# Lead-in of a four-layer streaming encoder: x tiles issued first with a semaphore each, input casts on VectorE, the gate round trip ahead of later x

### What is the reference?

```python
D_MODEL = 1024; BATCH = 8; SEQ = 2048; DEPTH = 4; CHUNK = 64   # D_FF = 4096

def hybrid_mixer(x, w_in, b_gate, w_conv, hn_g, w_pool, pool_scale, w_out):
    u = x @ w_in                                   # q, k, v, gates, output gate o, pooling columns p
    qk = silu(causal_conv(u[..., OFF_Q:OFF_V], w_conv))
    ...
    h = mlstm_chunkwise(q, k, v, i_pre, f_pre)     # needs the gates u[..., OFF_G:OFF_O] + b_gate
    ...                                            # layer norm of each head
    y_m = sigmoid(u[..., OFF_O:OFF_P]) * h
    y_p = multiscale_pool(u[..., OFF_P:D_IN], w_pool, pool_scale)
    return concatenate([y_m, y_p], -1) @ w_out

for l in range(DEPTH):
    mix = hybrid_mixer(x, ...)
    x = layer_norm(ALPHA * x + mix, ln1_g[l], ln1_b[l])
    x = layer_norm(ALPHA * x + square(relu(x @ w_ff1[l])) @ w_ff2[l], ln2_g[l], ln2_b[l])
```

### What was edited?

SyncE issues the four x tiles of the first segment before the small parameters, and each x tile has a semaphore of its own. GpSimd issues the first two mixer tiles (o and q) ahead of making the constants and the three first tiles of the other ring (k, p, v) and the pooling weights right after. The casts of x move from ScalarE to VectorE; in the first segment they alternate between two buffers. The x tiles of segment 1 are issued after the gate round trip, those of segments 2 and 3 after the first and the fifth output projection group of segment 0. The transposes of the parameters move to just before the first gate projection. The first layer-norm rows follow the x tiles of segment 1. The scheduler's model gets the same order, with a few priorities and lags altered.

```diff
 def work(L):
-            p.put("SP", k, 0.6, at("fill", 0, 0, {1: 3, 2: 5, 3: 6}[s], "Q") if s else None)
+            p.put("SP", k, 0.45, {0: None, 1: ("gate", 0, 0, 0, "SP"), 2: ("outp", 0, 0, 0, "PE"), 3: ("outp", 0, 0, 4, "PE")}[s])
             k = ("cast0", 0, s, c)
-            p.put("ACT", k, 1.06, ("x", 0, s, 3, "Q"), back("tr0", 0, n, 1, "PE"))
+            d = 2 if s == 0 else 1
+            p.put("DVE", k, 0.65, ("x", 0, s, c, "Q"), ("tr0", 0, (n - d) // 4, (n - d) % 4, "PE") if n >= d else None)
...
-                p.put("SP", ("rows", 0, 0, r), 0.8, lna_last)
+                p.put("SP", ("rows", 0, 0, r), 0.8, lna_last or ("x", 0, 1, 3, "SP"))
 def schedule(L):
-    p.part[("fm", 0, 0, 1, "POOL")][3].append(("x", 0, 0, 3, "Q"))
-    prio = {"f1": 5, "f2": 4, "lna1": 3, ...
+    prio = {"fm": 0, "ff": 0, "fwp": 0, "f1": 5, "f2": 4, "lna1": 3, ...
-            lag = (... 0.0 if e == e2 and e != "Q" else 2.2 if e == "Q" else ...)
+            lag = (... 0.0 if e == e2 else 2.2 if e == "Q" else ...)
-                    k = min(now, key=lambda k: (ready[k],))
+                    k = min(now, key=lambda k: (k[0] != "x" or k[2] > 0, ready[k]))
 def build(depth=4):
-        x_landed = [sem(f"x_landed{i}") for i in range(NSEG)]
+        x_landed = [sem(f"x_landed{i}") for i in range(NSEG * 4)]
         def pool_program():
             fill_gw(0)
+            fill_m(0)
+            fill_m(1)
             e.memset(ONESR[:], 1.0).then_inc(consts_made, 1)
...
+            for n in range(FRING):
+                fill_f(n)
+            fill_wp(0)
             q.wait_ge(consts_made, 27)
...
-                    if i == 1:
-                        q.wait_ge(x_landed[0], 64)
         def sp_program():
+            for t in range(4):
+                load_x(t)
             e.dma_start(out=PRMS[0:4 * L, 0, :], ...)
...
-                if kind == "x":
-                    if s and i == 0:
-                        landed(q, 0, "k" if s == 1 else "v")
-                    t = s * 4 + i
-                    e.dma_start(out=XF[:, t, :], in_=x_d[t * 128:(t + 1) * 128, :]).then_inc(x_landed[s], 16)
+                if kind == "x" and s:
+                    if s > 1:
+                        done(q, "outp", 0, 0, 0 if s == 2 else 4)
+                    load_x(s * 4 + i)
         def pe_program():
-            q.wait_ge(prm_landed, 16 * 4)
-            e.transpose(out=PS[2][:, 0:8 * L], ...)     # parameter transposes, five in all
+                if kind == "gate" and g == 0:
+                    q.wait_ge(prm_landed, 16 * 4)
+                    bank((2, 0), params_made, 3)
+                    e.transpose(out=PS[2][:, 0:8 * L], ...)
         def act_program():
-                if kind == "cast0":
-                    q.wait_ge(x_landed[s], 16 * 4)
-                    e.activation(out=XH[1][:, :], in_=XF[:, n, :], func=AF.Identity).then_inc(act_xh[0], 1)
         def dve_program():
+                if kind == "cast0":
+                    n = s * 4 + i
+                    d = 2 if s == 0 else 1
+                    q.wait_ge(x_landed[n], 16)
+                    if n >= d:
+                        done(q, "tr0", 0, (n - d) // 4, (n - d) % 4)
+                    e.tensor_copy(out=XH[0 if n < 4 and n % 2 == 0 else 1][:, :], in_=XF[:, n, :]).then_inc(xh_made[0], 1)
+                    continue
```

More of the change, by code:

```diff
@@ L110, in work @@
             k = ("x", 0, s, c)
-            p.put("SP", k, 0.6, at("fill", 0, 0, {1: 3, 2: 5, 3: 6}[s], "Q") if s else None)
+            p.put("SP", k, 0.45, {0: None, 1: ("gate", 0, 0, 0, "SP"), 2: ("outp", 0, 0, 0, "PE"), 3: ("outp", 0, 0, 4, "PE")}[s])
             p.put("Q", k, 2.4, k + ("SP",))
             k = ("cast0", 0, s, c)
-            p.put("ACT", k, 1.06, ("x", 0, s, 3, "Q"), back("tr0", 0, n, 1, "PE"))
+            d = 2 if s == 0 else 1
+            p.put("DVE", k, 0.65, ("x", 0, s, c, "Q"), ("tr0", 0, (n - d) // 4, (n - d) % 4, "PE") if n >= d else None)
             k = ("tr0", 0, s, c)
-            p.pe("tr0", k, 8, 1, 2, ("cast0", 0, s, c, "ACT"), size=128)
+            p.pe("tr0", k, 8, 1, 2, ("cast0", 0, s, c, "DVE"), size=128)
             p.put("ACT", k, 1.03, k + ("PE",), frees="bank")
@@ L133, in work @@
         if s == 0:
-            p.put("DVE", k, 0.1, before("gt3", 0, "DVE"))
+            p.put("DVE", k, 0.1 if g else 0.6, before("gt3", 0, "DVE") if g else k + ("PE",))
         k = K("gt0")
@@ L173, in conv @@
             k = K("uh", u)
-            p.put("POOL", k, 1.6, before("conv", 1, "PE") if u == 0 else K("conv", 0) + ("PE",), before("us", u, "POOL"), before("outp", 7, "PE") if u else None)
+            p.put("POOL", k, 1.6, None if g else ("gate", 0, 0, 0, "DVE"), before("conv", 1, "PE") if u == 0 else K("conv", 0) + ("PE",), before("us", u, "POOL"), before("outp", 7, "PE") if u else None)
             p.put("POOL", K("us", u), 0.3, K("proj", 4 * u + 3) + ("ACT",), k + ("POOL",))
@@ L213, in work @@
             k = K("outp", i)
-            res = (("cast0", 0, s, i % 4, "ACT"),) if l == 0 else (("lna2", l - 1, s, i % 4, "ACT"), ("lna2", l - 1, s, i % 4, "DVE"))
+            res = (("cast0", 0, s, i % 4, "DVE"),) if l == 0 else (("lna2", l - 1, s, i % 4, "ACT"), ("lna2", l - 1, s, i % 4, "DVE"))
             p.pe("big", k, 8, 1, 8, K("ht", i % 4) + ("DVE",), K("pmap", 3) + ("ACT",), *res)
@@ L307, in schedule @@
         key = ("ff", 0, 0, n)
-        old = f_list[n - FRING][2] + ("PE",) if n >= FRING else None
+        old = f_list[n - FRING][2] + ("PE",) if n >= FRING else ("fm", 0, 0, 1, "POOL")
         p.put("POOL", key, 0.95, old)
@@ L348, in schedule @@
             class_of[st[0]] = line
-    prio = {"f1": 5, "f2": 4, "lna1": 3, "lna2": 3, "lns1": 2, "lns2": 2, "tr1": 2, "tr2": 2, "cast0": 2, "tr0": 2}
+    prio = {"fm": 0, "ff": 0, "fwp": 0, "f1": 5, "f2": 4, "lna1": 3, "lna2": 3, "lns1": 2, "lns2": 2, "tr1": 2, "tr2": 2, "cast0": 2, "tr0": 2}
     phase, ahead = {}, []
@@ L396, in finish @@
             e2 = p.part[k][0]
-            lag = (FROM_PE if e == "PE" and e2 != "PE" else 0.0 if e == e2 and e != "Q" else 2.2 if e == "Q" else TO_PE if e2 == "PE" else HOP)
+            lag = (FROM_PE if e == "PE" and e2 != "PE" else 0.0 if e == e2 else 2.2 if e == "Q" else TO_PE if e2 == "PE" else HOP)
             if e == e2 == "PE":
@@ L678, in build @@
         dve_ap = {w: sem(f"dve_ap{w}") for w in (1, 2)}
-        act_xh = {w: sem(f"act_xh{w}") for w in (0, 1, 2)}
+        xh_made = {0: sem("dve_xh0"), 1: sem("act_xh1"), 2: sem("act_xh2")}
         act_xb = {w: sem(f"act_xb{w}") for w in (0, 1, 2)}
@@ L737, in fill_wp, with fill_m, fill_f @@
                 e.dma_start(out=WP[0][:, :, :], in_=w_pool_d[l].rearrange("g c d -> c g d")).then_inc(wp_landed, 16)
+            def fill_m(i):
+                e.dma_start(out=MR[i % MRING][:, :, :], in_=tile_of(*m_list[i][:2])).then_inc(m_landed[i % MRING], 16)
+            def fill_f(i):
+                e.dma_start(out=FR[i % FRING][:, :, :], in_=tile_of(*f_list[i][:2])).then_inc(f_landed[i % FRING], 16)
             fill_gw(0)
+            fill_m(0)
+            fill_m(1)
             e.memset(ONESR[:], 1.0).then_inc(consts_made, 1)
@@ L755, in pool_program @@
                 g = l * 4 + s
-                if kind == "fm":
-                    if i == 1:
-                        q.wait_ge(x_landed[0], 64)
[L759 to L765, removed]
+                if kind == "fm" and i >= MRING:
+                    done(q, *m_list[i - MRING][2])
+                    fill_m(i)
+                elif kind == "ff" and i >= FRING:
+                    done(q, *f_list[i - FRING][2])
+                    fill_f(i)
                 elif kind == "fgw":
@@ L768, in pool_program @@
                     fill_gw(l)
-                elif kind == "fwp":
-                    if l:
-                        done(q, "pmap", l - 1, 3, 3)
+                elif kind == "fwp" and l:
+                    done(q, "pmap", l - 1, 3, 3)
                     fill_wp(l)
@@ L824, in sp_program, with load_x @@
             q, e = Queue(nc.sync), nc.sync
+            def load_x(t):
+                e.dma_start(out=XF[:, t, :], in_=x_d[t * 128:(t + 1) * 128, :]).then_inc(x_landed[t], 16)
+            for t in range(4):
+                load_x(t)
             e.dma_start(out=PRMS[0:4 * L, 0, :], in_=hn_g_d.rearrange("l (h c) -> (l h) c", c=128)).then_inc(prm_landed, 16)
@@ L890, in pe_program @@
                 tok = slice(s * SEG, (s + 1) * SEG)
+                if kind == "gate" and g == 0:
+                    q.wait_ge(prm_landed, 16 * 4)
+                    bank((2, 0), params_made, 3)
+                    e.transpose(out=PS[2][:, 0:8 * L], in_=PRMS[0:8 * L, 0, :], identity=IDENTF[0:8 * L, 0:8 * L])
+                    for c in range(4):
+                        ins = e.transpose(out=PS[2][:, 128 + c * 8 * L:128 + (c + 1) * 8 * L], in_=PRMC[0:8 * L, c:512:4], identity=IDENTF[0:8 * L, 0:8 * L])
+                    ins.then_inc(params_made, 1)
```

(35 more changed lines are left out.)

### What does the profiler show before the change?

The page is one execution under the profiler, slowest core; times in us unless marked ns, Lnnn a source line. Parts: engine busy times, 40 slices in busy tenths (PEclk is TensorE's granted clock), DMA queues, the critical chain, the costliest instruction groups (busy, mean ns, idle before and its releaser), DMA issues.

```text
span 2970.4 us, 50182 instructions; the slowest of 8 cores (2942.8 to 2970.4 us)
## 1 busy us (share of the span) xinstructions
PE 2824.2 (95%) x16693; PEld 1358.4 (46%) x16693; DVE 1681.2 (57%) x3994; ACT 1105.6 (37%) x1776; POOL 495.6 (17%) x711
## 2 busy tenths in 40 slices
PE   3699999999999999999999999999999999999996
PEld 1344444444444444444444444444444444444442
DVE  0546664756377473764636655466655746378336
ACT  1553535443424444343433433325343353422111
POOL 1212222211111111211111121211111111111001
PEclk8899999999999999999999999999999999999998
DMA  9489998976665665757666566675665576656552
GB/s 197 77 121 133 147 138 122 142 113 95 97 94 86 100 101 86 103 76 118 96 91 104 86 97 89 93 109 94 92 101 86 87 116 97 94 78 129 85 81 76
DMA packets 283411, 306.42 MB, mean 103 GB/s; under 512 B 12120, under 2 KB 274808, under 8 KB 283160
## 3 DMA queue, kind: packets, MB, share of 16 engines
q0 software_dynamic: 272512, 269.04, 62.2%
q1 hardware_dynamic: 10648, 34.17, 4.2%
HBM read 563.56 MB, written 8.65 MB: 193 GB/s over the span
## 4 chain that ended last, share of the span: by engine, by line
PE 83%; DMA 7%; DVE 5%; issue 3%; ACT 2%; POOL 0%; SPq 0%; DVEq 0%; ACTq 0%; POOLq 0%
PE PS L1032 28%; PE PS L1023 25%; PE PS L913 13%; PE PS L1006 7%; PE PS L961 4%; DMA FR<-w_ff 3%; DMA gscr<-WS 2%; DMA FR<-w_in 1%; PE PS L1015 1%; PE PS L947 1%; DVE LST L1350 1%; DMA GF<-gscr 1%; DVE XF L1365 1%; PE PS L896 1%; PE PS L936 1%
## 5 line engine op out<-in xcount | busy, mean ns | idle before, releaser
L1032 PE MATMUL PS<-FR,H 128*128 128x512 bf16 x4096 | 931.9, 382 | 14.8 <-DMA FR<-w_ff 12.5
L1023 PE MATMUL PS<-XB,FR 128*128 128x512 bf16 x4096 | 929.5, 379 | 2.6 <-ACT H L1163 2.0
L1032 PEld LDWEIGHTS PS<-FR,H 128*128 128x128 bf16 x4096 | 398.5, 98 | 487.8 <-issue 31.0
L1023 PEld LDWEIGHTS PS<-XB,FR 128*128 128x128 bf16 x4096 | 395.0, 98 | 465.5 <-issue 7.2
L1163 ACT ACTIVATE H<-PS 128x512 bf16<-128x512 f32 x512 | 305.1, 597 | 759.7 <-PE PS L1023 758.3
L913 PE MATMUL PS<-XB,MR 128*128 128x512 bf16 x1984 | 469.5, 383 | 20.3 <-DMA MR<-w_in 20.2
L1374 DVE TENSOR_TENSOR H<-H 128x512 bf16<-128x512 bf16 x512 | 205.1, 422 | 466.0 <-ACT H L1163 464.8
L1387 DVE TENSOR_TENSOR XF<-XF,PS 128x512 f32<-128x512 f32 x384 | 255.5, 684 | 196.5 <-PE PS L1032 195.6
L913 PEld LDWEIGHTS PS<-XB,MR 128*128 128x128 bf16 x1984 | 206.6, 106 | 235.3 <-issue 33.6
L765 POOL DMA_DIRECT2D FR<-w_ff x144 | 129.9, 902 | 831.1 <-PE PS L1023 424.3
L821 POOL TENSOR_TENSOR LRS<-LVE,NHALF 128x1 f32<-128x1 f32 x128 | 105.5, 824 | 483.0 <-DVE LVE L1358 482.3
(11 more groups left out here) (139 smaller groups left out, 2228.7 us busy)
## 6 DMA issues: line engine op xcount, KB each, us to landing
FR<-w_ff POOLq DMA_DIRECT2D x144, 1024.0 KB, 9.8
MR<-w_in POOLq DMA_DIRECT2D x77, 1024.0 KB, 10.3
MR<-w_out POOLq DMA_DIRECT2D x32, 1024.0 KB, 10.6
XF<-x SPq DMA_DIRECT2D x16, 512.0 KB, 11.4
LNG<-ln_g SPq DMA_DIRECT2D x16, 512.0 KB, 8.5
LNB<-ln_b SPq DMA_DIRECT2D x16, 512.0 KB, 10.8
y<-XF SPq DMA_DIRECT2D x16, 512.0 KB, 2.7
FR<-w_in POOLq DMA_DIRECT2D x3, 1024.0 KB, 35.7
```

Source lines behind the costliest of these rows:

```text
L1023: ins = e.matmul(ps[:, :], lhsT=W[:, k, (j % 4) * 128:(j % 4 + 1) * 128], rhs=XB[:, k, tok], start=k == 0, stop=k == 7)
L1032: ins = e.matmul(ps[:, :], lhsT=H[:, j, p:p + 128], rhs=W[:, j, :], start=j == 0, stop=j == 7)
```

### How long did it take before?

| what | value |
|---|---|
| time, median of 3 runs | 2969.33 us (2953.31 to 3039.24) |
| the profiled execution's own time | 2971.53 us |
| its span (slowest core), cores | 2970.4 us; 2942.8 to 2970.4 |
| TensorE, VectorE, ScalarE, GpSimd busy | 95%, 57%, 37%, 17% |
| mean granted TensorE clock of the slowest core | 0.985 |
| DMA queue of GpSimd (weights), of SyncE | 269.04 MB, 62.2% of 16 engines; 34.17 MB, 4.2% |
| first transpose of x, first gate matmul | 24.13 us, 36.06 us |
| gate store issued, its reads issued | 60.34 us, 79.93 us |
| first MLP matmul on the chain | 178.75 us |

### Faster or slower?

New time over old: 0.9887, so faster.

The changed kernel takes 2932.27 us (median of 6 runs). The ratio to the kernel before is 0.9887, 95% interval 0.9865 to 0.9908, so it is faster by 1.13%, 33.5 us of 2969.33 (27 to 40 us by the interval).

What follows compares the result with a forecast made beforehand. It took TensorE's waits in the first 200 us as the bound: about 14 (casts), 16 (q), 10 (gate) and 4 us (clock) sum to 44 us, later x and fewer gaps offsetting; 2925 us predicted, between 2900 and 2952.

Steps and rivals of the forecast that it cites:

- where the time lies: TensorE, first 200 us: some 78 us idle, mostly waits of 25.3 us for x casts, 20.2 for q tile, 11.3 for gate arithmetic.
- the gate store: Lead-in, chain of waits: the gate store stands behind the later x tiles for 19.53 us in the same queue.
- the casts: Start of x: earlier first transposes and casting each tile on VectorE as it lands save about 14 of 25.3 us.
- the gate wait: Gate round trip ahead of later x, hidden behind the o and q projections: 10 of 11.3 us saved.
- the q tile's wait: TensorE's wait for the mixer weight tile holding q falls from 20.2 to about 4 us, 16 saved.
- a sum of 44 us: All savings together, 44 us, ahead of a stretch with TensorE busy 99.03 of 100 us, so reaching the end.
- the 4 us from the clock: Around the q projection TensorE's granted clock was 0.67; without that gap some 4 us more come back.
- the price of later x: 4 MB of x move later into the weight stream: a few microseconds back there.
- fewer gaps elsewhere: Outside the lead-in: as many microseconds gained from fewer gaps as later x gives back.
- The danger that was named: VectorE waits at casts for delayed x, stalling two later segments 20 us each; reshuffled schedule adds 6: 2975 us.

### Why was the prediction right in its direction, and too high in its sum?

**The main cause.** The kernel is faster by 33.5 us because two things that segment 0 needs before its k projection, the gate result and the q weight tile, no longer stand behind bulk transfers. Before, the gate transposes started on TensorE at 85.81 us and the q projection at 67.24; in the changed kernel at 33.72 and 37.70. The mixer of segment 0 is then over (segment 1's gate projection starts) at 114.18 us instead of 155.42. Each alone is not enough, since the later of the two sets the rest:

| kernel | q projection starts | gate transposes start | mixer of segment 0 over | ratio to before |
|---|---|---|---|---|
| before | 67.24 | 85.81 | 155.42 | 1 |
| changed | 37.70 | 33.72 | 114.18 | 0.9887 |
| changed, gate round trip behind later x | 83.18 | 79.20 | 156.61 | 1.000 |
| changed, q tile issued behind k, p, v | 64.13 | 36.56 | 136.15 | 0.9977 |
| changed, whole start order undone | 63.59 | 38.85 | 137.38 | 0.9961 |
| before, gate round trip ahead of later x | 64.90 | 72.53 | 137.35 | 0.9942 |

Put the gate behind x again and all of the gain is gone; put the q tile behind k, p and v again and 22.0 of the 41.2 us at the end of that mixer are gone. (In the row with the gate behind x, q starts late because TensorE's list has it after the gate, which makes that loss larger; in the last row the gate transposes stand behind most of the q projection and wait for nothing.) The ratios of the last three rows, 0.9977 (0.9946 to 1.0007), 0.9961 (0.9913 to 1.0009) and 0.9942 (0.9903 to 0.9980), do not tell these three apart. So both moves are shown to be needed; no run has the two alone in the kernel before, so that they are enough is not shown.

**Right: where the time lies, and the gate store.** It was forecast that the gain comes from three idle stretches of the first 200 us, and that the gate store's 19.53 us come from the x tiles ahead of it in its queue. It takes 4.37 us in the changed kernel while GpSimd's weight loads keep the DMA share at 0.97 (0 to 20 us) and 1.08 (20 to 40 us). The Trainium skill (DMA: Bandwidth & Descriptors, section Queues, rings and completion order) says that a DMA engine takes turns between the queue rows that have work; the trace agrees: beside the full queue of another engine the store took 4.37 us, and behind x tiles in its own queue 19.53 us, or 14.62 us with the gate round trip put behind x again.

**Right in size: the casts.** Of 25.3 us waiting for casts about 14 were to be saved; 25.3 went to 12.0, which is 13.3 saved. The reason was partly off. The remaining 8.0 us at the first transpose are a wait for GpSimd's constants. With the casts on ScalarE, still tile by tile, the first gate matmul came 3.3 us later, and with the whole start order undone, x behind the parameters, 2 us later; neither carries the step. What is left is that each tile is cast as it lands instead of after the last of four, and that the four land earlier. Before, the first two loads of layer-norm rows stood between the first x tile and the other three, and the last of these landed at 21.57 us; with the start order undone, but those rows still behind x, it landed at 13.75 us. These two were not tested apart.

**Wrong: the gate wait was not hidden.** 10 of 11.3 us were to be saved, with the round trip behind the o and q projections. In TensorE's order the gate transposes stand before the q projection, so only the o projection covers the trip: 5.3 us of waiting are left and 3.8 us more for the exponential (a table load of 1.28 us before it), 2.2 us saved. This was made good elsewhere, by luck: the q tile's wait fell by all of 20.2 us instead of 16, and the 6.0 us wait for the small parameters at the start, which the sum did not hold, is gone too. These four give 13.3 + 20.2 + 2.2 + 6.0 = 41.7 us; less 4.4 us for the pooling weights and 0.7 us for the first o tile, new waits that the sum did not hold, they are 36.6 of the 41.2 us measured at the end of that mixer (under 1 us of these waits lies behind it). The other 4.6 us were not traced to one cause. So a sum of 44 us came near the lead at that point, 41.2 us on this core and 44.2 in the mean of eight, though its terms were off.

**Not seen: the 4 us from the clock.** The granted clock from 60 to 80 us went from 0.67 to 0.91, but from 20 to 40 us it went from 1.00 to 0.84. The 32 matmuls of the q projection took 10.87 us before (7.25 and 3.62), and 31 of them 8.84 us in the changed kernel; those of the o projection took 7.48 us before, and 31 of them 8.93 us after. TensorE's busy time up to the end of the mixer of segment 0 fell by 2.5 us in all, from 80.71 to 78.22, and part of that is three x tiles that are now transposed later and matmul records that the trace lacks.

**Wrong: the price of later x.** A few microseconds were to be given back because 4 MB of x move into the weight stream, and as many to come from fewer gaps elsewhere, so the sum held nothing for it. It is 9 us at one place: the o tile of segment 1 takes 18.29 us to land beside the four x tiles of segment 3 (2 MB), and TensorE waits 9.01 us, so the lead shrinks from 41.2 to 32.0 us before the first MLP matmul (from 44.2 to 36.7 in the mean of eight cores). With the x tiles of segments 2 and 3 issued after that tile was in use, it landed in 11.74 us and TensorE still waited 3.81 us for it, so not all of the 9 us are due to x; but a later mixer tile then took 19.68 us and held TensorE for 9.11 us, and the first MLP matmul started no earlier. This term, put at nothing in the sum and 9.0 us in fact (7.5 in the mean), took the lead at the end of that mixer, which was near the 44 us forecast, down to the gain: 36.9 us in the mean span and 33.5 us by the ratio (2932.27 us against 2925). The 4.4 us for the pooling weights, last in GpSimd's queue behind five large tiles, belong to the new order of issue; whether the x tiles of segment 1, in transfer from 24.74 to 40.57 us, have a part in them is not shown.

**The danger that was named did not come.** VectorE was to be the way to a slower time, stalled at casts for delayed x. From 40 to 200 us none of its listed waits is for an x tile; the longest of all is 14.8 us for ScalarE's pooling copy.

### What carries over to other kernels?

Idle stretches that stand one after the other in a trace need not be savings that add: where two inputs are needed before the same work, the later one sets the time; here moving one of them left about half of the gain or less. A small round trip through memory belongs ahead of bulk loads in its own queue, and in the weight queue the tile that is needed first. And bulk loads that were moved out of a full stretch were paid for again here, at the ring tile that they met, wherever they were put; look for its landing time before counting the gain.

### What did the runs show of the hardware?

A 16 KB store took 4.37 us while another engine's queue kept the DMA engines full (4.97 to 6.71 us in three other runs), and 14.62 and 19.53 us behind x tiles in its own queue. The read of 8 KB took 1.71 us with the DMA engines nearly idle (share 0.05 to 0.09) and 5.65 us with them full (1.10). A weight tile of 1 MB took 11.74 us to land without x tiles beside it, 18.29 us beside four of them (2 MB) and 19.68 us beside eight (4 MB), four of which were nearly through, so 6.6 and 7.9 us more; in all three the next weight tile was issued 7 to 8 us later and shared the DMA engines.
